# The MLPs' up projection with weights as the left operand, features by tokens, and without its transposes

**Profile.** One profiled execution on the slowest core, in us unless ns is written; L12 is line 12 of the kernel. 1 busy time (PEld: TensorE's weight loads), 2 busy tenths in 40 slices (PEclk: granted clock), 3 DMA queues, 4 the chain that ended last, 5 costly groups with the idle time before them and its releaser, 6 DMA issues.

```text
span 2254.2 us, 25968 instructions
## 1 busy us (share of the span) xinstructions
PE 2189.3 (97%) x10076; PEld 1813.4 (80%) x10076; DVE 1645.7 (73%) x1744; ACT 987.7 (44%) x1334; POOL 34.2 (2%) x53
## 2 busy tenths in 40 slices
PE   5999999999999999999999899999999999999997
PEld 5878888887888888888887788877888888888885
DVE  5789888787887786787676888785664555464557
ACT  1125444445533443443443656536433544343442
POOL 0000000000000000000000000000000000000000
PEclk9789999999999999999999999999999999999999
DMA  9989888867998988899966755565666666666663
GB/s 347 381 299 350 320 316 297 313 233 266 337 335 294 332 331 315 288 355 322 321 245 207 263 201 194 188 218 184 228 228 215 211 228 205 214 216 227 218 229 110
DMA packets 262591, 596.41 MB, mean 265 GB/s; under 512 B 13426, under 2 KB 14788, under 8 KB 262468
## 3 DMA queue, kind: packets, MB, share of 16 engines
q1 hardware_dynamic: 254800, 579.45, 73.6%
q10 hardware_dynamic: 7668, 15.30, 2.2%
HBM read 592.60 MB, written 2.10 MB: 264 GB/s over the span
## 4 chain that ended last, share of the span: by engine, by line
PE 89%; DVE 6%; DMA 2%; issue 1%; ACT 1%; SPq 1%; DVEq 0%; ACTq 0%
PE pair L1630 25%; PE pair L1632 25%; PE pair L1631 24%; DVE w_lo L867 1%; PE turn L1524 1%; PE pair L1883 1%; PE pair L1885 1%; PE pair L1884 1%; DMA x<-in_x_dram 1%; PE pair L1650 1%; PE pair L1652 1%; PE pair L1651 1%; PE turn L1957 1%; PE turn L1938 1%; DVE acc L882 1%
## 5 line engine op out<-in xcount | busy, mean ns | idle before, releaser
L867 DVE TENSOR_TENSOR w_lo<-raw,w_hi 128x1024 fp32r<-128x1024 f32 x712 | 851.5, 1220 | 248.4 <-ACT w_hi L508 243.4
L508 ACT ACTIVATE w_hi<-raw 128x1024 fp32r<-128x1024 f32 x712 | 728.7, 1059 | 580.5 <-PE pair L1632 402.7
L1630 PE MATMUL pair<-w_hi,h_hi 128*128 128x512 f32 x1456 | 580.6, 399 | 3.5 <-DVE w_lo L867 2.7
L1632 PE MATMUL pair<-w_hi,h_lo 128*128 128x512 f32 x1456 | 568.0, 390 | 0.0
L1631 PE MATMUL pair<-w_lo,h_hi 128*128 128x512 f32 x1456 | 566.9, 389 | 0.0
L1630 PE MATMUL pair<-w_hi,f_hi 128*128 128x512 f32 x1056 | 413.8, 392 | 0.1
L1632 PE MATMUL pair<-w_hi,f_lo 128*128 128x512 f32 x1056 | 411.1, 389 | 0.0
L1631 PE MATMUL pair<-w_lo,f_hi 128*128 128x512 f32 x1056 | 410.8, 389 | 0.0
L895 DVE SCALAR_TENSOR_TENSOR acc<-ada_w,cvec,acc 128x1024 f32<-128x1024 f32 x300 | 383.8, 1279 | 2.2 <-DVE x L1252 1.1
L1630 PEld LDWEIGHTS pair<-w_hi,h_hi 128*128 128x128 f32 x1456 | 273.5, 188 | 60.3 <-DVE w_lo L867 3.6
L1632 PEld LDWEIGHTS pair<-w_hi,h_lo 128*128 128x128 f32 x1456 | 273.2, 188 | 58.4
(11 more groups left out here) (186 smaller groups left out, 1648.2 us busy)
## 6 DMA issues: line engine op xcount, KB each, us to landing
ada_w<-in_w_ada_dram SPq DMA_DIRECT2D x320, 512.0 KB, 6.0
raw<-in_w_up_dram SPq DMA_DIRECT2D x128, 1024.0 KB, 5.7
raw<-in_w_down_dram SPq DMA_DIRECT2D x128, 1024.0 KB, 5.2
raw<-in_a_w_qkv_dram SPq DMA_DIRECT2D x48, 1024.0 KB, 7.6
ada_f<-in_w_ada_dram SPq DMA_DIRECT2D x44, 512.0 KB, 10.6
raw<-in_b_w_qkv_dram SPq DMA_DIRECT2D x20, 1024.0 KB, 5.2
raw<-in_a_w_o_dram SPq DMA_DIRECT2D x16, 1024.0 KB, 6.3
raw<-in_b_w_o_dram SPq DMA_DIRECT2D x16, 1024.0 KB, 5.2
```

Source lines behind the costliest of these rows:

```text
L508: act.activation(w_hi[:, (b.n * SUB + n) % SPLITS], raw[:, slot, k:k + 2], ACT.Copy).then_inc(hi_ready, 1)
L867: dve.tensor_tensor(w_lo[:, slot, k:k + 2], raw[:, slot, k:k + 2], w_hi[:, (b.n * SUB + n) % SPLITS].bitcast(F32), ALU.subtract).then_inc( ...
L1630: pe.matmul(o, hi[:, kt, at], w[:, k], start=kt == 0, stop=False)
L1632: mm = pe.matmul(o, lo[:, kt, at], w[:, k], start=False, stop=kt == KT - 1)
```

**Starting point.**

- time, median of three runs: 2256.47 us
- the profiled execution's own time: 2255.99 us
- its span: 2254.2 us
- mean granted TensorE clock: 0.989
- TensorE matmuls busy: 2189.3 us, 97%, 10076 instructions
- TensorE weight loads busy: 1813.4 us, 80%, 10076 instructions
- VectorE busy: 1645.7 us, 73%
- ScalarE busy: 987.7 us, 44%
- chain that ended last, shares: PE 89%, DVE 6%, DMA 2%

**Computes.**

```python
D_MODEL = 2048; SEQ = 256; DEPTH = 2; D_FF = 4 * D_MODEL
def squared_relu_mlp(h, w_up, w_down):
    return jnp.square(jax.nn.relu(h @ w_up)) @ w_down
for i in range(DEPTH):
    ...                                   # modulation and a token mixer
    x = layer_norm(ALPHA * x + (1.0 + g_a) * y, ln_mix_g[i], ln_mix_b[i])
    h = x * (1.0 + sc_m) + sh_m
    y = squared_relu_mlp(h, w_up[i], w_down[i])
    x = layer_norm(ALPHA * x + (1.0 + g_m) * y, ln_mlp_g[i], ln_mlp_b[i])
```

**Change tried.** In 30 of the 32 up blocks, `block_up` takes 128x128 pieces of weights as the left operand and all 256 tokens of h as the moving one, with four pieces of 128 features for each 128 rows: 24 matmuls in a step. The result is features by tokens. It goes through ReLU into R as before, and ScalarE squares R itself (`up_squares`); VectorE makes the low part from that (`up_lows`). Only the first up block of each layer is still turned.

```diff
+            def up_squares(j):
+                def run():
+                    wait(act, f_ready, st.up.at())
+                    act.wait_ge(evacuated, st.block.at(-1) + 3)
+                    act.activation(SQ, R, ACT.Square)
+                    act.activation(f_hi[:, 4 * j:4 * j + 4], chunk(R), ACT.Square).then_inc(up_ready, 1)
+                    st.up.n += 1
+                return run
...
-                    block_(before=up_relu if i < 4 else None, later=(4, up_square(i)) if i < 4 else None, hooks=hk)
+                    block_(before=up_relu if i < 4 else None, later=(4, (up_squares if b else up_square)(i)) if i < 4 else None, hooks=hk)
...
+            def up_lows(i):
+                def run():
+                    st.up.n += 1
+                    dve.wait_ge(up_ready, st.up.at())
+                    dve.tensor_tensor(f_lo[:, 4 * i:4 * i + 4], chunk(SQ), f_hi[:, 4 * i:4 * i + 4].bitcast(F32),
+                                      ALU.subtract).then_inc(f_ready, 1)
...
-                           later=up_lo(i) if i < 4 else None, ada=mlp_pieces(b, halves), hooks=hooks)
+                           later=(up_lows if b else up_lo)(i) if i < 4 else None, ada=mlp_pieces(b, halves), hooks=hooks)
...
+            def block_up(hooks):
+                b = st.block
+                out_t = chunk(pair[:, b.n % 2])
+                for n in range(SUB):
+                    pe.wait_ge(lo_ready, b.at(0, SUB) + SUB + n + 1)
+                    if n == 0:
+                        pe.wait_ge(evacuated, b.at(1))
+                    w, wl = weights(b.n, n)
+                    for k in range(2):
+                        kt = 2 * n + k
+                        for f in range(4):
+                            at = slice(f * P, (f + 1) * P)
+                            pe.matmul(out_t[:, f], w[:, k, at], h_hi[:, kt], start=kt == 0 and f % 2 == 0, stop=False)
+                            pe.matmul(out_t[:, f], w[:, k, at], h_lo[:, kt], start=False, stop=False)
+                            mm = pe.matmul(out_t[:, f], wl[:, k, at], h_hi[:, kt], start=False,
+                                           stop=kt == KT - 1 and f % 2 == 1)
+                    mm.then_inc(used, 1)
+                    if n in hooks:
+                        hooks[n]()
+                b.n += 1
...
-                def one(i, hooks, last=False):
+                def one(i, hooks, first, last):
+                    if first:
+                        hooks[1] = turn_up
                     if i < 4:
-                        hooks[1] = turn_up_count
+                        st.up.n += 1
...
                     else:
-                        block_(h_hi, h_lo, hooks)
+                        block_up(hooks)
```

More of the change, by code:

```diff
@@ L59 @@
 T0_FIRST = 2
-T0_B = T0_FIRST + 16 + 4 * QUARTERS
+T0_B = T0_FIRST + 16 + 1
 CHUNKS = [(0, 0), (0, 1), (1, 0), (1, 1), (0, 2), (1, 2), (0, 3), (1, 3)]
@@ L269, in trunk @@
         f_ready = sem("f_ready")
+        up_ready = sem("up_ready")
         h_hi_ready = sem("h_hi_ready")
@@ L1897, in f_needs @@
                 pe.wait_ge(f_ready, st.up.at())
-            def turn_up_count():
-                turn_up()
-                st.up.n += 1
             def mlp(layer, site, base):
@@ L1920, in mlp @@
                     one(b % 8, {} if k is None else {2: gate_sum if k >= halves - 2 else mod_turn},
-                        last=b // 8 == QUARTERS - 1)
+                        first=b == 0, last=b // 8 == QUARTERS - 1)
             mlp(0, 1, 20)
```

**After the run.** The kernel now needs 4.0% more time.

The kernel became slower: 2346.55 us (median of three runs, 2344.6 to 2347.34) against 2256.47 us, a ratio of 1.0397 with a 95% interval of 1.0382 to 1.0412. That is 90 us more. The profiled execution took 2347.34 us, with a span of 2345.5 us and a mean granted clock of 0.975, where it was 0.989 before.

A forecast was written before the change was run, and what follows sets the result against it. The prediction took TensorE to bound the kernel in the MLPs: 2256.5 us, less 26.5 for the transposes, plus 13 for twice the matmuls at half the columns, gives 2243 us, range 2227 to 2305.

The forecast's parts named there:

- TensorE bounds the MLPs and only its own time counts: In the MLPs, ScalarE's and VectorE's work on a block's result runs beside TensorE's matmuls, so only TensorE's time counts.
- its matmuls follow one another without gaps: In the MLPs, TensorE's matmuls were claimed to run back to back, with no idle time between them.
- the new waits replace like by like, off the path, and cost nothing: The other two squares, extra reads of R and new waits replace like by like off the path, at no cost.
- the transposes cost 0.88 us a block, 26.5 us in all: Eight TensorE transposes per up block cost 0.88 us; thirty blocks lose them, saving 26.5 us.
- a 256-column matmul takes 0.1155 us and adds 13 us: Up blocks: 5760 matmuls of 256 columns at 0.1155 us, against 0.1133 by columns alone, add 13 us.
- the strongest way for the change to lose: Gap of 0.0134 us per matmul, not column: 0.120 us each, 38 us added, 2268 us; any slowdown over 0.2%: 0.39.
- a floor of 0.112 us: Spacing set by weight loads, from 16 one-column matmuls with loads in 1.79 us; almost exactly the 0.1133 us of streaming.

**Why the prediction was wrong.**

The prediction was 2243 us, faster, with a range up to 2305: 2256.5 us less 26.5 for the transposes, plus 13 for twice as many matmuls of half the columns. The kernel took 2346.55 us.

**The main cause of the 90 us** is TensorE's waiting for f_lo, the low part of an up result, which the down projection reads. `st.up.n` is the counter from which TensorE's wait for the up results, `f_needs`, takes its number, and the edit moved `st.up.n += 1` from behind the second step of the next block to before that block. The first down block of each round then asks at its first step for the fourth up result, which it needs only from its seventh. TensorE stood still eight times, 60.3 us in all, and behind each wait it ran at half clock for some microseconds. With that count alone put back the changed kernel took 2268.27 us: 78 of the 90 us are this.

Point by point:

- *That TensorE bounds the MLPs and only its own time counts* held, and it is why a wait on it is paid in full: 60.3 us of waiting and 17 us of half clock behind it are nearly all of the 78. That its matmuls follow one another without gaps held for the kernel before and not for the changed one.
- *That the new waits replace like by like, off the path, and cost nothing* is the step that failed: it put new waiting on TensorE at nothing, and 60.3 us of it came. The waits that the edit adds, on ScalarE and VectorE, did stay off the path (with the count put back TensorE waits nowhere for this f_lo). The prediction says nothing of TensorE's own wait, whose line isn't in the diff. But the number of that wait comes from a counter, and the diff moves the place where that counter rises. Reading `f_needs` at step 0 with the old and the new count (three results in the first round, now four) would have shown it before any run. The price could then have been read too: ReLU, the three weight splits, two squares and the low part that stand between the last up matmul and f_lo, 7 to 8 us, eight times.
- *That the transposes cost 0.88 us a block, 26.5 us in all* (30 x 0.88 is 26.4) held: with the up matmuls and the count as before and the transposes left out, and with them the layout that the down projection needs, the kernel took 2228.15 us, 28.4 us less than before (25 to 32 by the interval).
- *That a 256-column matmul takes 0.1155 us and adds 13 us* was mis-sized too. It takes 0.1200 us, and with only the up matmuls of the old kernel cut into halves the time rose by 37.4 us. This is what the prediction named as the strongest way for the change to lose: the gap of 0.0133 us over the columns' time at 2.4 GHz (0.2267 - 0.2133 with 512 columns, 0.1200 - 0.1067 with 256) is one per matmul. The 2268 us that it gave for this case is what the kernel took without the early count (2268.27 us). The 0.1155 us was put between a floor of 0.112 us, which the prediction read from weight loads with one column to move, and this gap; no row and no run shows it.
- *The clock* wasn't in the sum, as no idle time was. With the waits filled by matmuls whose result nobody reads the kernel took 2329.4 us, so the half clock cost 17 us of the 90. These matmuls left waits of 0.3 to 1.1 us, and the down blocks began almost as late as without them.

The terms close: 37.4 for the matmuls, less 28.4 for the transposes, plus 60.3 of waiting, plus 17.2 of clock, is 86.5 us of the 90 measured; the other 3.5 us lie within the uncertainty of the four comparisons.

So two things were wrong with the change as made. Without the early count it is still a loss of 0.5% (2268.27 us, a ratio of 1.0037 to 1.0067), since removing 8 transposes a block (0.9 us) costs 192 small matmuls in place of 96 large ones (192 x 0.0067 = 1.3 us).

**What to carry to other kernels.**

When a diff touches a counter from which semaphore waits take their numbers, write down the number of each wait before and after, also for waits whose lines are unchanged. Cutting the moving side of a matmul in half wasn't free at equal columns here (37.4 us for 2880 more matmuls): take the gap per matmul from the spacing of the large ones and multiply it by the matmuls added, before setting it against what is saved. And a wait on TensorE costs more than its own length if the clock falls in it: here 17 us on top of 60.

**What the runs showed of the hardware.**

- With 256 columns of fp32r and a weight load for each, matmuls start 0.1200 us apart, whichever operand is on the left; with 512 columns 0.2267. The excess over the columns' time at 2.4 GHz is about 0.0133 us in both. At half clock it vanishes: 512 columns start 0.427 us apart, which is 512 / 1.2 GHz. The Trainium skill, page "TensorE: Matmul & The Clock Gate", section "Back-to-back issue gap", gives as the gap of isolated single matmuls columns / 2.4 GHz plus 2.5 ns at full clock and no addition at half clock, and for a stream of weight loads and matmuls about 131 ns with 512 columns. The trace agrees at half clock; at full clock the addition is five times 2.5 ns for these fp32r matmuls, and 512 columns took 226.7 ns and not 131, and the measurement decides. Whether the excess belongs to the load or to the matmul wasn't tried.
- The granted clock fell to 0.50 in each of eight waits of 7.2 to 8.0 us, and in the one shown it was back at full after about 5 us of matmuls at 1.2 GHz. With the same waits filled, so that 0.3 to 1.1 us of each were left, it stayed at full. One wait of 2.0 us was followed by 3.4 us at half clock in the kernel with the count put back, and by none in the kernel before. The same page, section "Part 1: The HAM clock gate", describes these two levels and that idling throttles TensorE; the trace agrees, with 17 us for eight waits.
